# Expert weights cast to bf16 in DRAM ahead of the expert stage, and loaded by SyncE's hardware queue

## The edit

GpSimd issues 87 casting transfers from DRAM to DRAM for the last 29 experts, three for each: 20 of them in stage A, 32 in G (two in each of its 16 steps), 24 in B and 11 in C. In M, SyncE's hardware queue then loads the bf16 copies into the same three buffers, with one semaphore for each buffer. The first three experts are loaded as before. SyncE issues a step's weights behind the token rows of that step, and once the down products of the expert before are done; the rows of the next step are issued behind the weights. Some semaphores of stage A's stores are merged in pairs, which makes room for the new ones.

```diff
+    NPRE = NEXP - NBUF
+    WGS = dscr("WGS", [NPRE, 128, 4096], BF16)
+    WUS = dscr("WUS", [NPRE, 128, 4096], BF16)
+    WDS = dscr("WDS", [NPRE, 512, D], BF16)
...
+        def cast(e, m0, m1):
+
+            for m in range(m0, min(m1, 3 * NPRE)):
+                k, t = m // 3, m % 3
+                if t < 2:
+                    src = (ewg, ewu)[t][NBUF + k].rearrange("(p c) n -> p (c n)", c=8)
+                    e.dma_start(out=(WGS, WUS)[t][k], in_=src).then_inc(c_pre, 16)
+                else:
+                    e.dma_start(out=WDS[k], in_=ewd[NBUF + k]).then_inc(c_pre, 16)
...
# pool_A, in each of 32 steps
+                if n < NTW:
+                    cast(e, 5 * n // 8, 5 * (n + 1) // 8)
# sp_A, one of the merged pairs
-                    e.dma_start(out=GV[jo * 128:(jo + 1) * 128, :], in_=vbf[b2]).then_inc(st_gv[b2], 16)
+                    e.dma_start(out=GV[jo * 128:(jo + 1) * 128, :], in_=vbf[b2]).then_inc(st_gvg[b2], 16)
# pool_G, in each of 16 steps
                 e.tensor_tensor(out=osq.rearrange("p h d -> p (h d)"), in0=osb, in1=osb, op=ALU.mult).then_inc(pl_osq, 1)
+                cast(e, 20 + 2 * io, 22 + 2 * io)
# pool_B
+                if idx % 8 == 0:
+                    cast(e, 52 + idx // 8, 53 + idx // 8)
# pool_C, behind w_out and the first three experts
             for io in range(NTO):
+                cast(e, 76 + io, 77 + io)
...
# pool_M
-                if ex + NBUF < NEXP:
-                    load_expert(e, ex + NBUF)
...
# sp_M
+            e.wait_ge(c_pre, 16 * 3 * NPRE)
             for ex in range(NEXP):
...
+                k = ex - 1
+                if 0 <= k < NPRE:
+
+                    w = k % NBUF
+                    e.wait_ge(p_dn, DN0[k + 1])
+                    e.dma_start(out=wgb[w].rearrange("p c n -> p (c n)"), in_=WGS[k]).then_inc(lh_w[w], 16)
+                    e.dma_start(out=wub[w].rearrange("p c n -> p (c n)"), in_=WUS[k]).then_inc(lh_w[w], 16)
+                    e.dma_start(out=wdb[w], in_=WDS[k].rearrange("(c p) n -> p c n", p=128)).then_inc(lh_w[w], 16)
# pe_M, up (down likewise)
-                e.wait_ge(ld_wgu[b], 32 * (ex // NBUF + 1))
+                if ex < NBUF:
+                    e.wait_ge(ld_wgu[b], 32)
+                else:
+                    e.wait_ge(lh_w[b], 48 * (ex // NBUF))
```

More of the change, by code:

```diff
@@ L301, in build_program @@
         c_sp, c_pool, c_win, c_dve, c_zero = sem("c_sp"), sem("c_pool"), sem("c_win"), sem("c_dve"), sem("c_zero")
-        c_zx = sem("c_zx")
+        c_zx, c_pre = sem("c_zx"), sem("c_pre")
         def sp_const(e):
@@ L362, in build_program @@
         pl_rt, d_rope, pl_sq, d_nrm, d_nmax = sem("pl_rt"), sem("d_rope"), sem("pl_sq"), sem("d_nrm"), sem("d_nmax")
-        st_gv, st_gg, st_vs, st_qs, st_ks = sem2("st_gv"), sem2("st_gg"), sem2("st_vs"), sem2("st_qs"), sem2("st_ks")
+        st_gvg, st_qs, st_kvs = sem2("st_gvg"), sem2("st_qs"), sem2("st_kvs")
         a_bw, d_bw = sem("a_bw"), sem("d_bw")
@@ L570, in act_A @@
                         if io > 1:
-                            e.wait_ge(st_gg[b], 16 * (io // 2))
+                            e.wait_ge(st_gvg[b], 32 * (io // 2))
                         e.wait_ge(p_u, U["g", n] + 1)
@@ L596, in act_A @@
                     if n > 1:
-                        e.wait_ge(st_ks[b], 16 * (n // 2))
+                        e.wait_ge(st_kvs[b], 32 * (n // 2))
                     v = bank("ak", n)[:, :].rearrange("p (h d) -> p h d", h=8)
@@ L602, in act_A @@
                     if n > 1:
-                        e.wait_ge(st_vs[b], 16 * (n // 2))
+                        e.wait_ge(st_kvs[b], 32 * (n // 2))
                     e.activation(out=vab[b][:, 0:8, :], in_=bank("av", n)[:, :].rearrange("p (h d) -> p h d", h=8), func=AF.Copy).then_inc(a_av, 1)
@@ L658, in dve_A @@
                         if nown(n - 1) > nown(n - 2):
-                            e.wait_ge(st_gv[b], 16 * (nown(n - 2) // 2 + 1))
+                            e.wait_ge(st_gvg[b], 32 * (nown(n - 2) // 2 + 1))
                     e.tensor_copy(out=vbf[b], in_=bank("v", n)[:, :]).then_inc(d_v, 1)
                     if n > 1:
-                        e.wait_ge(st_vs[b], 16 * (n // 2))
+                        e.wait_ge(st_kvs[b], 32 * (n // 2))
                         e.wait_ge(d_vone, n - 1)
@@ L805, in sp_A @@
                         e.wait_ge(d_v, j + 1)
-                        e.dma_start(out=GV[jo * 128:(jo + 1) * 128, :], in_=vbf[b2]).then_inc(st_gv[b2], 16)
+                        e.dma_start(out=GV[jo * 128:(jo + 1) * 128, :], in_=vbf[b2]).then_inc(st_gvg[b2], 16)
                         e.wait_ge(a_g, jo + 1)
-                        e.dma_start(out=GG[jo * 128:(jo + 1) * 128, :], in_=gbf[b2]).then_inc(st_gg[b2], 16)
+                        e.dma_start(out=GG[jo * 128:(jo + 1) * 128, :], in_=gbf[b2]).then_inc(st_gvg[b2], 16)
                     e.wait_ge(a_av, j + 1)
                     e.wait_ge(d_vone, j + 1)
-                    e.dma_start(out=VS[j * 128:(j + 1) * 128, :], in_=vab[b2].rearrange("p h d -> p (h d)")).then_inc(st_vs[b2], 16)
+                    e.dma_start(out=VS[j * 128:(j + 1) * 128, :], in_=vab[b2].rearrange("p h d -> p (h d)")).then_inc(st_kvs[b2], 16)
                     if is_own(j):
@@ L815, in sp_A @@
                     e.wait_ge(d_rope, R0[j + 1])
-                    e.dma_start(out=KS[j * 128:(j + 1) * 128, :], in_=krb[b2]).then_inc(st_ks[b2], 16)
+                    e.dma_start(out=KS[j * 128:(j + 1) * 128, :], in_=krb[b2]).then_inc(st_kvs[b2], 16)
             for b in range(2):
-                e.wait_ge(st_gv[b], 16 * (NTO // 2))
-                e.wait_ge(st_gg[b], 16 * (NTO // 2))
+                e.wait_ge(st_gvg[b], 32 * (NTO // 2))
                 e.wait_ge(st_qs[b], 16 * (NTO // 2))
-                e.wait_ge(st_ks[b], 16 * (NTW // 2))
-                e.wait_ge(st_vs[b], 16 * (NTW // 2))
+                e.wait_ge(st_kvs[b], 32 * (NTW // 2))
             e.wait_ge(c_zero, 16 * (NROW // 128))
@@ L1457, in build_program @@
         ld_wgu, ld_wd = [sem("ld_wgu%d" % i) for i in range(NBUF)], [sem("ld_wd%d" % i) for i in range(NBUF)]
+        lh_w = [sem("lh_w%d" % i) for i in range(NBUF)]
         ld_ov, ld_xs = sem2("ld_ov"), sem2("ld_xs")
@@ L1608, in down @@
                 b, h = ex % NBUF, hid[ex % 2]
-                e.wait_ge(ld_wd[b], 16 * (ex // NBUF + 1))
+                if ex < NBUF:
+                    e.wait_ge(ld_wd[b], 16)
                 e.wait_ge(d_hid, HID0[ex] + 4)
```

## The computation

```python
def expert_block(args):
    xblk, eid = args
    return (jax.nn.silu(xblk @ w_gate[eid]) * (xblk @ w_up[eid])) @ w_down[eid]
...
h = h + mixed @ w_out[l]
u = _rmsnorm(h, norm2_w[l])
moe = _hier_moe(u.reshape(B * S, D), ...)      # 32 experts: w_gate, w_up 1024x512, w_down 512x1024
h = h + moe.reshape(B, S, D)
return _rmsnorm(h, final_norm_w)
```

## Where the time went without the edit

| what | value |
|---|---|
| time, median of 3 | 2145.19 us (2142.63 to 2147.95) |
| profiled execution: time, span of its slowest core | 2145.65 us, 2144.0 us |
| software queue: MB, share of the 16 DMA engines' span | 134.81 MB, 35.6% |
| hardware queue: MB, share | 155.59 MB, 23.8% |

### Its profile

How to read it: one execution, slowest core, us unless ns; L and a number is a source line. 1 busy time by engine, 2 the same in 40 slices (tenths; PEclk the granted TensorE clock), 3 DMA queues, 4 the chain that set the end, 5 groups by cost and what they waited for, 6 DMA issues and landing times.

```text
span 2144.0 us, 32406 instructions; the slowest of 8 cores (2119.9 to 2144.0 us)
## 1 busy us (share of the span) xinstructions
PE 1254.8 (59%) x10108; PEld 789.7 (37%) x10108; DVE 884.4 (41%) x1772; ACT 680.1 (32%) x1467; POOL 565.7 (26%) x634
## 2 busy tenths in 40 slices
PE   1788888875122235743578406866777667777500
PEld 0344454432011124532355204544444444454300
DVE  1335555644111224991222516433343333433246
ACT  1455555653233349871222101111111111111022
POOL 1224444421000013421111152433333333333100
PEclk9899999998555559975666658988888888888755
DMA  9543333340321111109832043999999999999498
GB/s 189 128 128 113 113 116 113 118 136 22 118 75 55 58 32 39 53 2 175 185 102 89 30 178 67 191 199 192 188 190 190 188 192 190 188 191 193 105 290 336
DMA packets 148417, 292.45 MB, mean 136 GB/s; under 512 B 34166, under 2 KB 79350, under 8 KB 138012
## 3 DMA queue, kind: packets, MB, share of 16 engines
q0 software_dynamic: 63040, 134.81, 35.6%
q1 hardware_dynamic: 85212, 155.59, 23.8%
HBM read 508.57 MB, written 104.03 MB: 286 GB/s over the span
## 4 chain that ended last, share of the span: by engine, by line
PE 31%; DMA 30%; ACT 12%; issue 11%; DVE 8%; POOL 5%; SPq 1%; POOLq 1%; ACTq 1%; DVEq 0%
DMA YT<-arena 19%; PE p_pf L426 7%; DMA arena<-YT 4%; PE p_pf L1592 3%; PE p_pf L1604 3%; PE p_pf L446 2%; DMA arena<-w_in 2%; DMA arena<-MG 2%; DMA arena<-GV 2%; PE p_pf L1236 2%; ACT arena L1104 2%; PE p_pf L1218 2%; PE p_pf L1220 1%; ACT arena L507 1%; PE p_pf L1616 1%
## 5 line engine op out<-in xcount | busy, mean ns | idle before, releaser
L1592 PE MATMUL p_pf<-arena 128*128 128x192 bf16 x2048 | 214.9, 272 | 168.7 <-DVE arena L1759 132.3
L426 PE MATMUL p_pf<-arena 128*128 128x512 bf16 x1024 | 269.9, 415 | 9.5 <-DMA arena<-w_in 9.5
L1592 PEld LDWEIGHTS p_pf<-arena 128*128 128x128 bf16 x2048 | 195.6, 108 | 187.3 <-issue 175.7
L1680 ACT ACTIVATE arena<-p_pf 128x192 f32<-128x192 f32 x128 | 42.0, 331 | 418.0 <-PE p_pf L1592 231.6
L426 PEld LDWEIGHTS p_pf<-arena 128*128 128x128 bf16 x1024 | 99.8, 104 | 126.6 <-issue 41.1
L1507 POOL DMA_INDIRECT arena<-ewg,arena x30 | 31.2, 1040 | 413.7 <-PE p_pf L1643 381.0
L1104 ACT ACTIVATE arena<-p_pf,arena 128x512 bf16<-128x512 f32 x192 | 128.6, 839 | 15.0 <-PE p_pf L1053 14.2
L1604 PE MATMUL p_pf<-arena 128*128 128x512 bf16 x480 | 131.1, 434 | 2.1 <-DVE arena L1759 1.2
L1766 DVE TENSOR_TENSOR arena<-arena,p_pf 128x512 bf16<-128x512 f32 x30 | 73.0, 2432 | 104.6 <-PE p_pf L1604 101.2
L895 PE MATMUL p_pb<-arena 128*128 128x128 bf16 x192 | 25.9, 307 | 115.2 <-DVE arena L954 61.4
L1725 DVE SCALAR_TENSOR_TENSOR arena<-arena 128x2 f32<-128x2 f32 x32 | 5.4, 170 | 202.2 <-DMA YT<-arena 202.2
(11 more groups left out here) (254 smaller groups left out, 2727.8 us busy)
## 6 DMA issues: line engine op xcount, KB each, us to landing
arena<-ewg POOLq DMA_DIRECT2D x32, 1024.0 KB
arena<-ewu POOLq DMA_DIRECT2D x32, 1024.0 KB
arena<-ewd POOLq DMA_DIRECT2D x32, 1024.0 KB
arena<-xw SPq DMA_DIRECT2D x48, 512.0 KB, 4.7
XB<-arena SPq DMA_DIRECT2D x78, 258.0 KB, 5.5
arena<-YT SPq DMA_DIRECT2D x16, 1024.0 KB, 13.9
arena<-XB SPq DMA_DIRECT2D x62, 258.0 KB
arena<-XB SPq DMA_DIRECT2D x64, 129.0 KB
```

The costliest lines, as they stand in the source:

```text
L426: ins = e.matmul(t[:, 0:c1 - c0], lhsT=xnT[i % 2][:, c, :], rhs=win[:, c, c0:c1], start=(c == 0), stop=(c == 7))
L1592: ins = e.matmul(pf[u % 3][:, t * 256:t * 256 + CAP], lhsT=w[:, c, fc * 128:(fc + 1) * 128], rhs=xT[ex % 2][:, c, :], start=(c == 0), stop ...
```

## Expected

The prediction took stage M to be bound by the software queue, busy 90.2% of the 16 engines' time. From 2145 us it took M's gain of 70 and added 100 lost (G 85, elsewhere 15): 2175 us, between 2070 and 2240.

## On the chip

Slower: a run takes 15.7% more time than it did.

The changed kernel takes 2481.84 us (2476.95 to 2488.21, four runs) where the kernel before takes 2144.05 us beside it: a ratio of 1.1574, with a 95% interval of 1.1543 to 1.1605. It is 338 us slower. The slowest core of the profiled execution is core 4, with a span of 2479.7 us.

What follows compares the result with a forecast made beforehand.

Steps and rivals of the forecast that it cites:

- the one of 15 us for A, B and a late load of w_out together: Stages A, B and the late w_out load: together they lose some 15 us.
- about 6.3 us of all 16 engines each: Casts moved ahead of M: not removed, each still takes about 6.3 us of all 16 DMA engines.
- give back about 70 us: Stage M: gains about 70 us once the casting reads are taken out of it.
- a step of 21 to 22 us: Stage M, one expert: 15 us to the rows' landing plus 6.7 us behind it, against 24.4 us before.
- not 15: Stage M: 15 us from the down products of the expert before to the landing of the next rows.
- the 6.7 us: Stage M: transposes and down products behind the rows' landing take 6.7 us.
- lose 85 us: Stage G: 85 us lost, as GV and key loads land only when the casts are done.
- a step of 19.5 us: Stage G: a step of about 19.5 us, where it took 14 us before.
- 12.6 us were counted for two casts: Stage G: two casts issued just ahead of the GV load add 12.6 us to it.
- the strongest way to a faster kernel: Whole kernel: fast hardware loads in M and small loads slipping through in G, ending at 2060 us; faster by over 0.3%: chance 0.34.
- a step of 18 us in M: Stage M, faster case: hardware loads near 430 GB/s bring the step near 18 us.
- small loads in G that slip between the packets of the casts: Stage G, faster case: small loads slip between the casts' packets, at a cost of 40 us.

## Looking back

### Why the prediction was wrong

The side was right and the size was not. The forecast was 2175 us (2070 to 2240), and 2481.84 us came out. The main cause of the outcome is that the 87 casts in DRAM, moved ahead of the experts, hold the DMA engines while small loads on the chain wait: with the casts alone, and the experts' weights loaded as before, the kernel took 2461.25 us against 2158.31 us, 303 us of loss. The other 55 us in the trace come from stage M, where the token rows of the next expert queue behind 3 MB of weights.

The step that failed most is the one of 15 us for A, B and a late load of w_out together, for which the prediction gives no working. B lost 88.2 us, C 59.9 and A 10.5 us, 158.6 us in all. In B, SyncE stood at two loads of VS (288 KB each) for 92 us. In C it was not w_out that came late (TensorE waited 47.0 us for it, 47.8 before) but the 128 KB loads of MG: 61.3 us of waiting, 20.0 before.

The price of a cast, "about 6.3 us of all 16 engines each", fails with it in B. It fits in G, where a cast took 6.6 us, with the engines idle between casts. In B, where casts kept them busy, it was 9.2 us in the changed kernel and 9.4 us with the casts alone. Twenty-four of those are 220 to 226 us in a stage that lasted 195.5 us: the casts don't fit, where by 6.3 us each (151 us) they would have. With half of each cast's bytes, which do fit, B lost only 13.0 us.

Stage M was said to give back about 70 us, by a step of 21 to 22 us in place of 24.4 us. It lost 55.2 us (791.6 against 736.4 us). The mechanism was named rightly: rows behind weights that wait for the down products before. The terms were short. From the release of SyncE to the landing of the rows it is 16.3 us, not 15. The tail on TensorE is 8.9 us, not 6.7: the 6.7 us were read where TensorE had not paused, and it now waits about 9 us for rows in each step. The granted clock of M went from 0.86 to 0.83, and the eight down products of one row block, 1.83 us before, took 2.90 and 3.53 us in two steps. The step is so 25.2 us, longer than the 24.4 us of before, and it begins with the second expert, where before the first three, whose weights lay ready, took about 17 us each. The order is what costs it: with SyncE issuing the rows first, M took 504.7 us on a core of the undisturbed die, at a step of 15.6 us. The Trainium skill, in DMA: Bandwidth & Descriptors, Queues, rings and completion order, says that on each engine the descriptors of one queue are consumed in ring order; the trace agrees, as WGS, WUS, WDS and then XB land 5.4, 8.1, 12.0 and 11.9 us after their issues.

Stage G was said to lose 85 us, by a step of 19.5 us, since the load of GV would land when the casts issued before it are done. It lost 129.9 us, at a step of 22.1 us. That mechanism is the one that the trace shows: casts issued at 714.0 and 714.6 us land by 730.8 us, GV at 731.5 us. Only the size was off: 12.6 us were counted for two casts, and they take 14.4 and 16.2 us to land. Half casts, which land in 8.6 to 9.8 us, left 58.0 us of loss.

Why a cast costs 9.4 us under load can be put in bytes, as an estimate that no run tried. A cast of 2 bytes written reads 4, so the 100 GB/s written in B (22.55 MB in 225 us) are 300 GB/s of DRAM traffic for the core. In M before, over 660 us, about 14 of the software queue's 103.87 MB were outputs (the changed kernel's software queue, left with the outputs, moved 13.33 MB in 26 steps), and 90 MB were weights, read at twice their bytes; with 21 MB of rows that makes about 325 GB/s. The two are nearly alike. The Trainium skill, in HBM Reference, Specifications (TRN2), gives about 358 GB/s for each core when both of a pair run, and both estimates lie somewhat under it. A forecast by that traffic would have been 3/2 of 6.0 us, or 9 us a cast.

As the strongest way to a faster kernel, the prediction named a step of 18 us in M and small loads in G that slip between the packets of the casts, and put the end at 2060 us; by its own terms (27 steps shorter by 6.4 us, 40 us lost in G, 15 elsewhere) it would be about 2027 us. The fast step is real, 15.6 us, but only after SyncE's order was changed. The small loads did not slip through, whether packets were long or short. With packets of 2 KB they landed after 12.3 us in G, and the kernel took 2544.05 us.

### What to carry to other kernels

Transfers moved from a stage that the DMA engines bound into stages where they look idle aren't free: look there for small loads on the chain, how long after a large transfer's issue they are issued, and whether that transfer has landed by then. Half the casts' bytes cost 62 us and all of them 303 us. The share of busy time doesn't tell where there is room: A, with a DMA share of 0.44 before, took 20 casts for 10.5 us, and B, with 0.10, took 24 for 88.2 us. Putting more of them in A was not tried. The price of a transfer has to be read where the engines are as full as they will be: the same cast took 6.6 us of them in one stage and 9.2 us in another. And when two kinds of loads come to share one queue, the ones that the next step needs go ahead of the ones that wait for a buffer: one number in SyncE's program was worth about 290 us of M on one die, though the other die lagged and the kernel's loss fell only from 338 to 201 us.

### What the runs showed that was not expected

The cast from DRAM to DRAM ran at 93 to 100 GB/s written where casts had the engines nearly to themselves in B, while the casting loads into SBUF ran at 157 GB/s on average with the scatters (103.87 MB in 660 us). The issue of a 288 KB load by SyncE, 1.3 us at most before, took 55.0 and 37.2 us while casts filled the engines. With 2 KB packets GpSimd itself stood 14.8, 47.4 and 50.2 us before single issues of casts. And with the token rows ahead, one die of the two was 125 to 184 us behind the other (medians of their cores) in each of five executions. In the traces of both chips a step on it has 4.6 us that are attributed to nothing; the cause stays open.
